# A transformer layer with sparse and window attention on 8 cores: dealing out the attention's work items in a new order

## The chip, the cores and the metric

The kernel runs on the 8 cores of one Trainium2 chip. Each core runs the same program on its own share of the queries and there is no exchange between cores. The time is that of the device, in microseconds (us), of the slowest core. The spans and granted clocks are those of the profiled execution; everything read from its trace is from core 5, the slowest.

## The reference

One layer over a sequence of 16384 tokens with a model width of 1024. `u = rms_norm(x)`, then `u @ w_in` gives queries, keys, values and gates of two attentions:

- **NSA**: 8 query heads in 2 groups, head size 64. Three branches share the queries: *cmp* (keys and values compressed from blocks of 32 tokens at stride 16 by a two-layer gelu network), *sel* (the 16 best blocks of 64 tokens for each query, chosen by the sum of the cmp probabilities over the block), and *win* (the last 512 tokens). sel and win add a relative-position bias, and each branch is weighted by a sigmoid gate.
- **SWA**: 8 query heads in 2 groups, window of 128, with a sink term in the softmax.

```
sc = q·kc * scale;  pc = softmax(sc where cmp_end <= t);  oc = pc @ vc
ps[block] = sum over heads and over the cmp positions of the block of pc      # block scores
idx = top16(ps, with the first and the two current blocks forced)
o_s = softmax(q·k[idx] * scale + bias) @ v[idx]
o_w = softmax(q·k_win * scale + bias, within 512) @ v_win
h = x + rms_norm((sig(ga)*(o_a @ w_up_nsa) + sig(gb)*(o_b @ w_up_swa)) @ w_out)
out = h + rms_norm(relu(rms_norm(h) @ w_mlp_in)**2 @ w_mlp_out)
```

## The kernel before

The sequence is 128 chunks of 128 queries. A core owns 16 of them, j = 0 to 15, chunk 8j + c for core c, so that chunk j of every core sees 8(j+1) key tiles of 128 tokens. Four stages follow each other, each closed by `end_stage`, at which all engines wait for all others.

**Stage A** (`stage_a`, 0 to 452 us) computes the keys and values of the whole sequence on every core, in 32 blocks `tb` of 512 tokens. SP loads 2 MB of x for each block in two halves (`load`, L385). ACT squares it, PE sums the squares, ACT makes the factor, DVE writes the normalized `uT` (L494), and PE projects it (L566, L576, L581, L595). SP's queue also stores: the normalized own chunks to `uo_d` (L419), the keys and values for the compression to `kcnT` and `vcnT` in pieces of 128 blocks (L393, rows of 256 B), the own chunks' window tiles as six DMAs for each j (L403 to L406), and it loads the block indicators into partitions 64 to 126 of the keys (L424). SP handles these in the order of the code, so a load of x stands behind the stores ahead of it.

**Stage C** (`stage_c`, 452 to 567) makes the queries of the own chunks and compresses keys and values. The inputs of the compression come back from scratch through POOL's queue, `x2_load` (L681): two DMAs for each of four operands, rows of 2 KB, 2 MB for each operand. Operand 0 is asked for at the start, 1 after 24 of 32 query tiles, 2 after all 32 and behind the weights of the value network, 3 after the first four `hidden` blocks.

**Stage D** (`stage_d`, 567 to 1967) is the attention. Its unit is the **pair**: up to two key tiles of one pass, 128 x 512 scores each (4 heads x 128 queries). For pair q, PE computes the scores into `psS[q % 2]` (`scores`, L1002, and for biased tiles a second matmul that adds the bias, L1004), ACT takes the exponential of the pair in one instruction (L955), and PE multiplies by the values into a bank `psO` (`values`, L1020, 4 matmuls of 65 columns for each tile). PE's order is written out: scores(q+2), values(q), then the extra work placed after pair q. scores(q+2) waits for the exponential of pair q, as they share a buffer. The pairs of a **pass** (one branch, one chunk j, one group g) run one after the other, and `psO` has two banks that change with each pass. There are 1296 pairs in 128 passes:

- cmp(j, g): j//2 + 1 tiles, the last one masked by a second matmul; win(j, g): 5 tiles, all biased, the fifth alone in a pair of half width; swa(j, g): 2 tiles, both biased. These are the **local** passes.
- sel(j, g): 8(j+1) tiles, of which the last 8 (4 pairs) are biased ("near"), the first 8j are not ("far"). All keys are visited, and those of blocks that weren't chosen are masked by 62 extra rows of the score matmul, which come from `pick` and `trb`.

`AttnPlan.block(j)` puts the six local passes of chunk j+1 ahead of sel(j, 0) and sel(j, 1). `put` places by hand, after a certain pair of a certain pass, the work of DVE and PE: `norm` (division by the sums and accumulation), `band` (block sums of the cmp probabilities by matmul against a 0/1 matrix of up to 256 columns, two halves for each group, L1040, then DVE scales them, L1102 to L1111), `pick` (top 16 on DVE), `trb` (the mask transposed on PE, copied into the query operand `QA` by DVE), `fcopy` and `fin` (output cast, transposed, stored). DVE copies each finished bank out (L1134) and a chain of small instructions follows. The probabilities of cmp lie in `PC`; ACT may overwrite them once the band matmuls of the pass before have run. In POOL's queue 96 DMAs cast the weights of the last stage into scratch, one after each of the first 96 passes (L881).

**Stage E/F** (`stage_ef`, 1967 to 2707) computes gates, projections and the MLP in 8 blocks of 256 tokens. The normalized chunks come back from `uo_d` (`u_load`, L1225), rows of 512 B, beside 12 MB of weights.

Of the kernel before, what the change touches and what calls it, by code (L numbers as in the profile page):

```python
# [20 lines left out]
EB = 256  # L21
# [27 lines left out]
class Pass:  # L49
# [3 lines left out]
    def __init__(self, idx, kind, j, g, n, p0):  # L53
        self.idx, self.kind, self.j, self.g, self.n, self.p0 = idx, kind, j, g, n, p0
        self.npair = (n + 1) // 2
        self.last = p0 + self.npair - 1
        self.then = [[] for _ in range(self.npair)]

    def width(self, pi):
        return min(2, self.n - 2 * pi)  # L60

# [8 lines left out]

class AttnPlan:


    def __init__(self):
        self.passes, self.pairs, self.by = [], [], {}
        self.ch = [Chunk(j) for j in range(NOWN)]
        for j in range(-1, NOWN):
            self.block(j)
        last = self.by["sel", NOWN - 1, 1]
        self.put(last, last.npair - 1, Work("norm", last), Work("fcopy", j=NOWN - 1),  # L80
                 Work("fin", j=NOWN - 1, half=0), Work("fin", j=NOWN - 1, half=1))
        self.band_of, self.trb_of, self.fin_of, normed = {}, {}, {}, set()
        nn = nm = 0
        for ps in self.passes:
            assert ps.idx < NOT or ps.idx - NOT in normed
            for w in [w for ws in ps.then for w in ws]:
                if w.kind == "norm":
                    normed.add(w.ps.idx)
                elif w.kind == "fin":
                    w.no, nn = nn, nn + 1  # L90
                    self.fin_of[w.j, w.half] = w.no
                elif w.kind in ("band", "trb"):
                    w.no, nm = nm, nm + 1
                    if w.kind == "band":
                        self.band_of[w.ps.j, w.ps.g, w.half] = w.no
                    else:
                        self.trb_of[w.j, w.g] = w.no

    def run(self, kind, j, g, n):
        ps = Pass(len(self.passes), kind, j, g, n, len(self.pairs))  # L100
        self.passes.append(ps)
        self.by[kind, j, g] = ps
        self.pairs += [(ps, pi) for pi in range(ps.npair)]
        return ps

    def put(self, ps, pi, *work):
        ps.then[min(pi, ps.npair - 1)] += work

    def block(self, j):

        k, put = j + 1, self.put
        if k < NOWN:
            c, w, s = [], [], []
            for g in range(2):
                c.append(self.run("cmp", k, g, self.ch[k].nct))
                w.append(self.run("win", k, g, 5))
                s.append(self.run("swa", k, g, 2))
            put(w[0], 0, Work("band", c[0], half=0))
            if j >= 1:
                put(w[0], 1, Work("norm", self.by["sel", j - 1, 1]))  # L120
            put(w[0], 2, Work("band", c[0], half=1))
            if j >= 1:
                put(s[0], 0, Work("fcopy", j=j - 1))
            if j == 0:
                put(w[0], 1, Work("pick", self.by["cmp", 0, 0]))
                put(s[0], 0, Work("pick", self.by["cmp", 0, 1]))
            put(c[1], 0, Work("norm", c[0]))
            put(w[1], 0, Work("band", c[1], half=0))
            put(w[1], 1, Work("norm", w[0]))
            put(w[1], 2, Work("band", c[1], half=1))  # L130
            if j == 0:
                put(c[1], 0, Work("trb", j=0, g=0))
                put(w[1], 0, Work("trb", j=0, g=1))
            put(s[1], 0, Work("norm", s[0]))
            if j == -1:
                put(s[1], 0, Work("norm", c[1]), Work("norm", w[1]), Work("norm", s[1]))
        if j < 0:
            return
        S = [self.run("sel", j, g, self.ch[j].nkt) for g in range(2)]
        if k == NOWN:  # L140
            put(S[0], 1, Work("norm", self.by["sel", j - 1, 1]))
            put(S[0], 3, Work("fcopy", j=j - 1))
            put(S[1], 2, Work("norm", S[0]))
        if j >= 1 and k == NOWN:
            put(S[0], 6, Work("fin", j=j - 1, half=0))
            put(S[0], 8, Work("fin", j=j - 1, half=1))
        if k < NOWN:
            put(S[0], 3, Work("norm", c[1]))
            put(S[0], 5, Work("norm", w[1]))
            put(S[0], 7, Work("norm", s[1]))  # L150
            put(S[0], 9, Work("pick", c[0]))
            put(S[0], 14, Work("pick", c[1]))
            put(S[1], 1, Work("norm", S[0]))
            put(S[1], 2, Work("trb", j=k, g=0))
            if j >= 1:
                put(S[1], 4, Work("fin", j=j - 1, half=0))
            put(S[1], 6, Work("trb", j=k, g=1))
            if j >= 1:
                put(S[1], 8, Work("fin", j=j - 1, half=1))


def build():
# [18 lines left out]
    indic = inp("indic", [63, S], BF16)  # L181
# [9 lines left out]
    band_in = inp("band", [128, 8, 256], BF16)  # L191
# [21 lines left out]
    kw_d = scratch("kw_d", [64, 16, 2, 640])  # L213
    vw_d = scratch("vw_d", [128, 16, 5, 2, 65])
    k2_d = scratch("k2_d", [64, 16, 2, 256])
    v2_d = scratch("v2_d", [128, 16, 2, 2, 65])
# [21 lines left out]
    with root:  # L238
# [7 lines left out]
        uE0 = KC[:].rearrange("p g (a n) -> p (g a) n", n=EB)  # L246
# [26 lines left out]
        band = sbP("band", [128, 8, 256], BF16)  # L273
        ident = sbP("ident", [128, 128], BF16)
# [16 lines left out]
        uq = [x[:].rearrange("p k n -> p (k n)").bitcast(BF16).rearrange("p (k n) -> p k n", k=8) for x in xq]  # L291
# [5 lines left out]
        def query(n, p_q):  # L297

            hp, ob = QT[n]
            for kc in range(8):  # L300
                mm = PE.matmul(p_q[:], WQ[hp // 4][:, kc, 128 * (hp % 4):128 * (hp % 4) + 128], uq[ob // 2][:, kc, 512 * (ob % 2):512 * (ob % 2) + 512],
                               start=(kc == 0), stop=(kc == 7))
            mm.then_inc(q_mm, 1)


        def stage_a():
# [7 lines left out]
            uT = [uTw[:, 4096 * i:4096 * i + 4096].rearrange("p (k n) -> p k n", k=8) for i in range(2)]  # L314
# [3 lines left out]
            kst = [sbA(f"kst{i}", [128, 640], BF16) for i in range(2)]  # L318
            k2st = [sbA(f"k2st{i}", [128, 256], BF16) for i in range(2)]
# [7 lines left out]
            def group(i, tb):  # L327


                if i == 0:  # L330
                    return 2 * (tb // 4) + 1, 128 * (tb // 4), tb % 4
                m = (tb + 2) // 4
                return 2 * m, max(0, 128 * m - 64), tb - max(0, 4 * m - 2)
# [1372 lines left out]
```

## Time and profile before

| | |
|---|---|
| Time, three runs | 2707.09, 2707.11 and 2827.58 us, median 2707.11 |
| Profiled execution | 2709.25 us, span of the slowest core 2707.4 us |
| Spans of the 8 cores | 2682.4 to 2707.4 us, clock 0.979 to 0.982 |
| PE busy | 2433.4 us (90%), 23408 matmuls |
| ACT busy | 1694.9 us (63%) |
| DVE busy | 916.6 us (34%) |
| POOL busy | 87.1 us (3%) |
| Chain that ended last | PE 50%, ACT 29% (28% the exponential, L955), DMA 6%, issue 6%, DVE 5%, SP's queue 4% |

Busy PE is not PE at its peak: the ends of matmuls are modelled and overlap. The chain of waits follows the work that ended last back to what released it. A row of the timeline gives the start, the length, the engine, the line, the operation and, in brackets, how long the engine stood idle before it and who ended that. A merged row (x26) covers 26 instructions without a gap over 0.15 us between them.

### The profile page before, as it was taken

Reading aid. Unit: us, or ns where it says so; the run is one execution under the profiler, and the core shown is the slowest. Engines: PE = TensorE matmul, PEld = TensorE weight load, DVE = VectorE, ACT = ScalarE, POOL = GpSimd, SP = SyncE. Lnnn points to the kernel's source line nnn. Section 1 sums busy time; section 2 is a strip of 40 time slices with the busy share of each in tenths; the row PEclk is TensorE's granted clock in tenths of the full one; section 3 lists DMA queues with packets and bytes.
Section 4 is the critical chain, followed back from the end, with each engine's and each line's share of the span. In section 5 each row is a group of like instructions: output and inputs, shape, how many; then the busy total and the mean of one; then the engine's idle time right before and its main releaser. Section 6 shows DMA issues by size and latency. Waiting matters only on the chain.

```text
span 2707.4 us, 62941 instructions; the slowest of 8 cores (2682.4 to 2707.4 us)
## 1 busy us (share of the span) xinstructions
PE 2433.4 (90%) x23408; PEld 1632.5 (60%) x23408; DVE 916.6 (34%) x2319; ACT 1694.9 (63%) x1892; POOL 87.1 (3%) x178
## 2 busy tenths in 40 slices
PE   6998998977888888988988888888879979999998
PEld 3554554434555555555555555555468868888887
DVE  4766663145533332303212030300014552232222
ACT  4454451135789999999898989899924423333222
POOL 0000000110000000000000000000000000000000
PEclk9999999988999999999999999999989989999999
DMA  8899987945432332303100000000173342011000
GB/s 222 232 242 235 237 244 171 206 78 79 73 60 51 52 52 42 53 15 48 31 9 16 10 16 10 7 5 6 71 249 106 110 161 105 32 44 52 32 17 32
DMA packets 218627, 237.95 MB, mean 88 GB/s; under 512 B 110544, under 2 KB 193616, under 8 KB 209216
## 3 DMA queue, kind: packets, MB, share of 16 engines
q1 hardware_dynamic: 189200, 169.91, 22.2%
q0 software_dynamic: 29056, 63.85, 12.5%
q8 instruction: 200, 3.28, 0.5%
q14 instruction: 91, 0.75, 0.1%
q10 hardware_dynamic: 80, 0.16, 0.0%
HBM read 223.22 MB, written 73.20 MB: 109 GB/s over the span
## 4 chain that ended last, share of the span: by engine, by line
PE 50%; ACT 29%; DMA 6%; issue 6%; DVE 5%; SPq 4%; ACTq 1%; DVEq 0%; POOL 0%; POOLq 0%
ACT PT L955 28%; PE psS L1002 6%; PE pG L1386 6%; PE pZ L1409 4%; PE pU L1409 4%; PE pG L1300 4%; PE psS L1004 3%; DMA xq<-xb 3%; PE pU L1386 3%; PE psO L1020 3%; PE p_v L595 2%; PE pZ L1325 2%; SPq L403 2%; PE pU L1312 2%; PE psM L1040 1%
## 5 line engine op out<-in xcount | busy, mean ns | idle before, releaser
L955 ACT ACTIVATE PT<-psS 128x1024 bf16<-128x1024 f32 x1216 | 1164.7, 1012 | 126.3 <-PE psS L1004 97.5
L1002 PE MATMUL psS<-QA,KT 127*128 127x512 bf16 (+1 forms) x2176 | 668.2, 378 | 108.4 <-ACT PT L955 72.9
L1020 PEld LDWEIGHTS psO<-VAf,PT 128*128 128x128 bf16 x8704 | 410.4, 97 | 273.7 <-issue 23.8
L1020 PE MATMUL psO<-VAf,PT 128*128 128x65 bf16 x8704 | 443.8, 194 | 10.1 <-DVE OT L1134 7.0
L1134 DVE COPY OT<-psO 128x260 f32<-128x260 f32 x128 | 54.8, 428 | 813.9 <-PE psO L1020 803.5
L1002 PEld LDWEIGHTS psS<-QA,KT 127*128 127x128 bf16 (+1 forms) x2176 | 148.9, 96 | 212.2 <-issue 191.0
L494 DVE SCALAR_TENSOR_TENSOR uTw<-xq,gn,rs 128x512 bf16<-128x512 f32 x256 | 172.5, 746 | 134.7 <-ACT rs L459 127.8
L450 ACT ACTIVATE WQ<-xq 128x2048 bf16<-128x2048 f32 x64 | 121.2, 1911 | 116.4 <-DMA xq<-xb 115.0
L1575 DVE TENSOR_TENSOR GH<-yT 128x512 bf16<-128x512 bf16 x128 | 54.4, 425 | 316.5 <-ACT yT L1491 316.5
L1386 PE MATMUL pG<-u,W1m 128*128 128x256 bf16 x1376 | 158.5, 273 | 0.0
L1004 PE MATMUL psS<-uTw,ident 128*128 128x512 bf16 x384 | 149.5, 389 | 0.0
L1386 PEld LDWEIGHTS pG<-u,W1m 128*128 128x128 bf16 x1376 | 134.6, 98 | 15.6
L1409 PE MATMUL pU<-GH,KT 128*128 128x256 bf16 x1024 | 114.4, 273 | 0.0
L1409 PE MATMUL pZ<-GH,KT 128*128 128x256 bf16 x1024 | 114.4, 273 | 0.0
L595 PE MATMUL p_v<-WV,uTw 128*128 128x128 bf16 (+3 forms) x1024 | 111.5, 267 | 0.0
L1409 PEld LDWEIGHTS pZ<-GH,KT 128*128 128x128 bf16 x1024 | 100.2, 98 | 11.6
L1409 PEld LDWEIGHTS pU<-GH,KT 128*128 128x128 bf16 x1024 | 100.2, 98 | 11.6
L1419 ACT ACTIVATE GH<-pG 128x512 bf16<-128x512 f32 x64 | 38.2, 597 | 106.1 <-PE pG L1300 105.9
L1491 ACT ACTIVATE yT<-pG 128x512 bf16<-128x512 f32 x86 | 51.4, 597 | 83.9 <-PE pG L1386 80.9
L546 PE MATMUL p_st<-WQ,ones 128*128 128x512 bf16 x256 | 66.8, 400 | 39.6 <-ACT WQ L450 39.6
L595 PEld LDWEIGHTS p_v<-WV,uTw 128*128 128x128 bf16 x1024 | 83.4, 98 | 19.8
L1523 DVE TENSOR_TENSOR tE<-pU,GH 128x512 f32<-128x512 f32 x64 | 44.0, 688 | 138.3 <-PE pU L1312 138.1
(216 smaller groups left out, 2808.1 us busy)
## 6 DMA issues: line engine op xcount, KB each, us to landing
xq<-xb SPq DMA_DIRECT2D x64, 1024.0 KB, 10.5
w_d<-w_m POOLq DMA_DIRECT2D x64, 256.0 KB, 4.9
xoE<-xT_own SPq DMA_DIRECT2D x8, 1024.0 KB, 5.7
W1m<-w_d POOLq DMA_DIRECT2D x2, 4096.0 KB, 25.0
ht_d<-xoE SPq DMA_DIRECT2D x8, 1024.0 KB, 5.4
KT<-w_d POOLq DMA_DIRECT2D x2, 4096.0 KB, 13.1
QA<-qn_d SPq DMA_DIRECT2D x88, 64.0 KB, 2.5
xoE<-ht_d SPq DMA_DIRECT2D x5, 1024.0 KB, 5.9
```

What stands on the lines that cost most here:

```text
L450: ACT.activation(sq[:, 4 * h:4 * h + 4, :], xt[s][:, 4 * h:4 * h + 4, :], AF.Square).then_inc(squared, 1)
L494: DVE.scalar_tensor_tensor(uT[s][:, kc, :], xt[s][:, kc, :], gn[:, 0, kc:kc + 1], rs[s][:], ALU.mult, ALU.mult).then_inc(u_done, 1)
L546: mm = PE.matmul(p_st[:], ones[:], sq[:, kc, :], start=(kc == 0), stop=(kc == 7))
L595: mm = PE.matmul(pv, u[:, kc, 128 * t4:128 * t4 + 128], WV[:, kc, 0:w], start=(kc == 0), stop=(kc == 7))
L955: ACT.activation(probs(ps, pi), psS[q % 2][:, 0:ps.width(pi), :].rearrange("p a c -> p (a c)"), AF.Exp).then_inc(exp_done, 1)
L1002: mm = PE.matmul(psS[q % 2][:, h2, :], lhsT, rhs, start=True, stop=not biased)
L1004: mm = PE.matmul(psS[q % 2][:, h2, :], ident[:], bias, start=False, stop=True)
L1020: mm = PE.matmul(psO[ps.idx % 2][:, 65 * h:65 * h + 65], pr[:, h2 * 512 + 128 * h:h2 * 512 + 128 * h + 128], v, start=(i == 0 and h == 0), ...
L1134: DVE.tensor_copy(OT[ps.idx % NOT][:].rearrange("p h e -> p (h e)"), psO[ps.idx % 2][:, 0:260]).then_inc(evacuated, 1)
L1300: mm = PE.matmul(pG[n % 2][:, a, :], Wg[:, kc, a, fc * 128:(fc + 1) * 128], uE[eb % 2][:, kc, :], start=(kc == 0), stop=(kc == 7))
L1386: mm = PE.matmul(pH[n % 3][:, b, :], W1m[:, kc, hc * 128:(hc + 1) * 128], u2[:, kc, :], start=(kc == 0), stop=(kc == 7))
L1409: mm = PE.matmul(pF[m % 2][:, b, :], W2m[m // 2][:, hc, c0:c0 + 128], hid[:, hc, :], start=(hc == 0), stop=(hc == 31))
```

## The change

In stage D the order of the pairs changes. `spread` deals the local pairs of (j+1, g), then the near pairs of sel(j, g), out evenly between the far pairs of sel(j, g). Passes are thus open two at a time, and there are three `psO` banks, given out by `banks()`; `psN` is gone and the output transposes of `fin` use `psM`. `order_work()` replaces the places written by hand: it goes through the pairs and places ready work by urgency against a credit of 0.46 for each tile, at most one item with PE work after a pair, and for j > 2 none when pair q+2 isn't far. The block sums use a 0/1 matrix of 33 columns for each cmp tile (32 blocks and one more that the next tile shares): for all but the last tile two matmuls, of 32 columns and of 1. Their scale is the reciprocal that `norm` of the cmp pass has computed, so two small DVE instructions of each half go and `band` waits for that `norm`. `PC` is split between the two groups while j < 8. POOL's casts follow every 12 pairs.

In scratch, `uo_d`, `kcnT` and `vcnT` are laid out by runs: what one store writes is contiguous for each partition (2 KB and 4 KB). The window tiles go into two tensors with one DMA each. The indicators have 64 rows in place of 63. `uT` and `uE` are read in pieces of 128 columns. `x2_load` reads rows of 256 B, with 16 DMAs for a key operand and 18 for a value operand.

```diff
+def spread(far, others):
+    out, t = [], 0
+    for i, pair in enumerate(others):
+        upto = (i + 1) * len(far) // (len(others) + 1)
+        out += far[t:upto] + [pair]
+        t = upto
+    return out + far[t:]
...
+        first = [local[0, 0], local[0, 1]]
+        self.pairs += first[0][0] + first[1][0] + first[0][1] + first[0][2] + first[1][1] + first[1][2]
+        for j in range(NOWN):
+            for g in range(2):
+                sel = self.run("sel", j, g, self.ch[j].nkt)
+                near = [pair for pair in sel if not pair.far]
+                beside = sum(local.get((j + 1, g), []), [])
+                self.pairs += spread(sel[0:4 * j], beside + near)
...
+            credit = min(credit + 0.46 * pair.width, 1.0)
+            biased = q + 2 < len(self.pairs) and not self.pairs[q + 2].far and ps.j > 2
+            while todo and (credit > 0 or end):
+                can = [w for w in todo if ready(w) and (w.kind not in ("band", "trb", "fin") or (not biased and last_pe + 1 <= q) or end)]
...
+                place(min(can, key=urgency))
...
-    kcnT = scratch("kcnT", [128, 16, 1024])
-    vcnT = scratch("vcnT", [128, 16, 1024])
+    kcnT = scratch("kcnT", [128, 8, 16, 128])
+    vcnT = scratch("vcnT", [128, 9, 16, 128])
...
-    uo_d = scratch("uo_d", [128, 8, 2048])
+    uo_d = scratch("uo_d", [128, 16, 8, 128])
...
-                        for g in range(2):
-                            SP.dma_start(out=kw_d.ap()[:, j, g, :], in_=kst[b][64 * g:64 * g + 64, :]).then_inc(own_out[b], 16)
-                            SP.dma_start(out=k2_d.ap()[:, j, g, :], in_=k2st[b][64 * g:64 * g + 64, :]).then_inc(own_out[b], 16)
-                        SP.dma_start(out=vw_d.ap()[:, j], in_=vst[b][:]).then_inc(own_out[b], 16)
-                        SP.dma_start(out=v2_d.ap()[:, j], in_=v2st[b][:]).then_inc(own_out[b], 16)
+                        SP.dma_start(out=ko_d.ap()[:, j], in_=kst[b][:]).then_inc(own_out[b], 16)
+                        SP.dma_start(out=vo_d.ap()[:, j], in_=vst[b][:].rearrange("p t g e -> p (t g e)")).then_inc(own_out[b], 16)
...
-                src = (kcnT, vcnT)[kv].ap()[64 * g:64 * g + 64].rearrange("p (ul b) n -> p b ul n", b=2)
+                src = (kcnT, vcnT)[kv].ap()[64 * g:64 * g + 64].rearrange("p m (ul b) n -> p m b ul n", b=2)
                 for b in range(2):
-                    POOL.dma_start(out=X2[i][64 * b:64 * b + 64], in_=src[:, b]).then_inc(x2_in[i], 16)
+                    dst = X2[i][64 * b:64 * b + 64]
+                    if kv == 0:
+                        for ul in range(8):
+                            POOL.dma_start(out=dst[:, ul].rearrange("p (m n) -> p m n", n=128), in_=src[:, :, b, ul]).then_inc(x2_in[i], 16)
+                    else:
+                        for ul in range(8):
+                            POOL.dma_start(out=dst[:, ul, 64:960].rearrange("p (m n) -> p m n", n=128), in_=src[:, 1:8, b, ul]).then_inc(x2_in[i], 16)
+                        POOL.dma_start(out=dst[:, :, 0:64], in_=src[:, 0, b, :, 0:64]).then_inc(x2_in[i], 16)
+                        POOL.dma_start(out=dst[:, :, 960:1024], in_=src[:, 8, b, :, 0:64]).then_inc(x2_in[i], 16)
...
-            psO = [psD(f"psO{i}") for i in range(2)]
-            psN, psM = psD("psN"), psD("psM")
+            psO = [psD(f"psO{i}") for i in range(3)]
+            psM = psD("psM")
...
-                for ps in plan.passes:
-                    if ps.idx < len(casts):
-                        POOL.wait_ge(o_done, ps.last + 1)
+                for n, (dst, src, cast_done) in enumerate(casts):
+                    POOL.wait_ge(o_done, 12 * n + 12)
...
                         if w.kind == "band":
-                            for i in range(w.ps.n):
+                            for i in reversed(range(w.ps.n)):
+                                last = i == w.ps.n - 1
+                                n = ns - 32 * i if last else 32
                                 for a in range(2):
...
-                                    mm = PE.matmul(psM[:, 256 * a:256 * a + ns], PC[:, i, h * 128:(h + 1) * 128], band[:, i, 0:ns],
+                                    mm = PE.matmul(psM[:, c0:c0 + n], pc, sums[:, min(i, 1), 0:n],
+                                                   start=(last and a == 0), stop=(last and i == 0 and a == 1))
+                                    if not last:
+                                        mm = PE.matmul(psM[:, c0 + 32:c0 + 33], pc, sums[:, min(i, 1), 32:33],
+                                                       start=False, stop=(i == 0 and a == 1))
...
-                    chained(DVE.tensor_scalar(r2, psM[:].rearrange("p (a c) -> p a c", a=2)[:, :, 0], 1e-30, None, ALU.max))
-                    chained(DVE.reciprocal(r2, r2))
```

## Rows read from the trace of the kernel before

**Rows 1.** Windows, stages: length, busy (x) PE PEld DVE ACT POOL; clock, DMA, GB/s.
```profile
0.00:452.00 452.00, 396.71 (x2464) 219.51 (x2464) 279.39 (x514) 196.01 (x195) 19.58 (x52) 0.98 0.87 228
452.00:567.00 115.00, 112.05 (x576) 50.38 (x576) 15.92 (x26) 21.69 (x32) 10.59 (x17) 0.97 0.73 159
567.00:1967.00 1400.00, 1219.94 (x14038) 738.68 (x14034) 379.75 (x1267) 1237.64 (x1299) 54.31 (x104) 0.98 0.21 38
1967.00:2707.00 740.00, 704.71 (x6336) 623.90 (x6336) 241.50 (x512) 239.56 (x366) 2.66 (x5) 0.98 0.26 86
```
**Rows 2.** Chain of waits, stage A: start us, length us, what.
```profile
36.53 2.21 PE p_v L595 x32
...
60.03 2.21 PE p_v L595 x32
...
255.51 9.77 SPq L403
...
395.92 2.21 PE p_v L595 x32
```
**Rows 3.** Timeline, end of stage A: start, length, what, idle before it.
```profile
435.61 10.05 SPq L393 DMA_DIRECT2D vcnT<-band  x1
...
452.17 5.21 PE L301 MATMUL p_q<-xq,WQ 128*128 128x512 bf16 x16 [11.39 <-SPq L259]
```
**Rows 4.** Windows, one store of an output half in stage D (columns as rows 1).
```profile
1644.00:1648.00 4.00, 3.84 (x54) 2.49 (x52) 1.83 (x3) 4.00 (x5) 0.00 (x0) 1.00 0.16 37
```
**Rows 5.** Stage C: timeline of an operand's load, and waits (total, times, longest).
```profile
489.02 1.40 POOL L681 DMA_DIRECT2D xq<-kcnT  x2 [11.36 <-PE p_h L301]
...
PE p_h L755 <- DMA xq<-vcnT: 2.8, 1, 2.8
```
**Rows 6.** Line 653, loads of the network's weights with a cast.
```profile
DMA to landing us min/median/max: 11.4/15.0/18.6
```
**Rows 7.** Timeline of ACT, stage D.
```profile
1618.51 14.41 ACT L955 ACTIVATE PT<-psS 128x1024 bf16<-128x1024 f32 x15 [0.25 <-PE psO L1020]
1633.26 2.14 ACT L955 ACTIVATE PT<-psS 128x1024 bf16<-128x1024 f32 x2 [0.33 <-PE psS L1004]
...
1717.08 52.68 ACT L955 ACTIVATE PT<-psS 128x1024 bf16<-128x1024 f32 x55 [1.39 <-PE psS L1002]
1770.09 2.14 ACT L955 ACTIVATE PT<-psS 128x1024 bf16<-128x1024 f32 x2 [0.33 <-PE psS L1004]
1772.44 20.27 ACT L955 ACTIVATE PT<-psS 128x1024 bf16<-128x1024 f32 x21 [0.21 <-PE psS L1004]
```
**Rows 8.** Timeline of PE, stage D, from far pairs to near pairs.
```profile
1632.07 0.38 PE L1002 MATMUL psS<-QA,KT 126*128 126x512 bf16 x1
...
1632.94 0.40 PE L1020 MATMUL psO<-VAf,PT 128*128 128x65 bf16 x8
1633.18 0.38 PE L1002 MATMUL psS<-QA,KT 126*128 126x512 bf16 x1
```
**Rows 9.** Timeline of PE: block sums of 8 tiles, and 32 one-column matmuls.
```profile
1566.08 1.80 PE L1040 MATMUL psM<-band,PC 128*128 128x240 bf16 x16
...
502.11 0.94 PE L786 MATMUL p_c<-posc,WQ 128*128 128x1 bf16 x32
```
**Rows 10.** Timeline of ACT: first exponential of stage D and the last two.
```profile
570.95 0.60 ACT L955 ACTIVATE PC<-psS 128x512 bf16<-128x512 f32 x1
...
1956.10 2.14 ACT L955 ACTIVATE PT<-psS 128x1024 bf16<-128x1024 f32 x2 [0.21 <-PE psS L1004]
```
**Rows 11.** Windows, the start of stage D (columns as rows 1).
```profile
592.00:617.00 25.00, 15.07 (x113) 7.59 (x111) 14.11 (x59) 9.07 (x11) 2.58 (x5) 0.73 0.55 88
```
**Rows 12.** Groups by line: busy, mean ns | idle. Mask added, operand in four pieces.
```profile
L1004 PE MATMUL psS<-cmpm,ident 128*128 128x512 bf16 x32 | 12.4, 387 | 0.0
```
**Rows 13.** Timeline, first blocks of stage E/F.
```profile
1989.21 9.88 PE L1300 MATMUL pG<-uE,KT 128*128 128x256 bf16 x64 [5.99 <-DMA uE<-uo_d]
...
2014.95 3.25 PE L1300 MATMUL pG<-KC,KT 128*128 128x256 bf16 x16 [4.50 <-DMA KC<-uo_d]
```

More of the change, by code:

```diff
@@ L49, with __init__ @@
 class Pass:
-    def __init__(self, idx, kind, j, g, n, p0):
-        self.idx, self.kind, self.j, self.g, self.n, self.p0 = idx, kind, j, g, n, p0
+    def __init__(self, kind, j, g, n):
+        self.kind, self.j, self.g, self.n = kind, j, g, n
         self.npair = (n + 1) // 2
-        self.last = p0 + self.npair - 1
-        self.then = [[] for _ in range(self.npair)]
+        self.p0 = self.last = self.bank = self.before = self.no = None
     def width(self, pi):
         return min(2, self.n - 2 * pi)
+class Pair:
+    def __init__(self, ps, pi):
+        self.ps, self.pi = ps, pi
+        self.width = ps.width(pi)
+        self.far = ps.kind == "sel" and 2 * pi < 8 * ps.j
+        self.then = []
 class Work:
@@ L68, in __init__ @@
         self.no = None
+def spread(far, others):
[5 more added lines that the diff above has]
+    return out + far[t:]
 class AttnPlan:
+    COST = dict(norm=1.2, band=0.6, pick=2.0, trb=1.0, fcopy=1.0, fin=0.5)
     def __init__(self):
-        self.passes, self.pairs, self.by = [], [], {}
         self.ch = [Chunk(j) for j in range(NOWN)]
-        for j in range(-1, NOWN):
-            self.block(j)
@@ L79, in __init__ @@
[L79 to L83, printed above, removed]
-        for ps in self.passes:
[L85 to L113, printed above, removed]
-            for g in range(2):
[L115 to L159, printed above, removed]
@@ new lines, in __init__ @@
+        self.by, self.passes, self.pairs = {}, [], []
+        local = {(k, g): [self.run("cmp", k, g, self.ch[k].nct), self.run("win", k, g, 5), self.run("swa", k, g, 2)]
+                 for k in range(NOWN) for g in range(2)}
+        first = [local[0, 0], local[0, 1]]
[6 more added lines that the diff above has]
+                self.pairs += spread(sel[0:4 * j], beside + near)
@@ new lines, in __init__, with run, banks @@
+        self.banks()
+        self.order_work()
+    def run(self, kind, j, g, n):
+        ps = Pass(kind, j, g, n)
+        self.by[kind, j, g] = ps
+        return [Pair(ps, pi) for pi in range(ps.npair)]
+    def banks(self):
+        free, users = [0, 1, 2], [None] * 3
+        ended = []
+        for q, pair in enumerate(self.pairs):
+            ps = pair.ps
+            pair.start = ps.p0 is None
+            if pair.start:
+                ps.p0, ps.left, ps.bank = q, ps.npair, free.pop(0)
+                ps.before, users[ps.bank] = users[ps.bank], ps
+                self.passes.append(ps)
+            ps.left -= 1
+            pair.stop = ps.left == 0
+            if pair.stop:
+                ps.last, ps.no = q, len(ended)
+                ended.append(ps)
+                free.append(ps.bank)
+        self.ended = ended
@@ L418, in sp @@
                         SP.wait_ge(u_done, 8 * (tb + 1))
[L419 removed]
+                        SP.dma_start(out=uo_d.ap()[:, j], in_=uT[1][:, 3]).then_inc(uo_out, 16)
                     if tb:
@@ L981, in scores @@
                         PE.wait_ge(exp_done, q - 1)
-                    for h2 in range(ps.width(pi)):
+                    for h2 in range(pair.width):
                         i = 2 * pi + h2
@@ L1027, in pe @@
                 scores(1)
-                for ps, pi in plan.pairs:
-                    if ps.p0 + pi + 2 < len(plan.pairs):
-                        scores(ps.p0 + pi + 2)
-                    values(ps, pi)
-                    for w in ps.then[pi]:
+                for q, pair in enumerate(plan.pairs):
+                    if q + 2 < len(plan.pairs):
+                        scores(q + 2)
+                    values(q)
+                    for w in pair.then:
                         if w.kind == "band":
```

287 lines of the change are left out of this document (180 added, 107 removed).

## The prediction

> **What bounds the kernel now.** I read the stages first, then in each the waits that end last. The sum is made against the profiled execution: 2709.25 us, a span of 2707.4 and 1.85 around it. The median of the runs is 2.1 below it. A measurement of this kernel can tell about 2% (54 us) from no change.
>
> Four stages end with all engines [rows 1]. In stage A PE is busy for 397 of 452 us, and where it isn't, the chain goes through SP's queue and loads of x: SP sat for 9.77 us in issuing one store [rows 2]. One block takes (60.03 - 36.53)/2 = 11.75 us when nothing is late. From block 0 to block 28 that makes 329.0; it took 359.4, so 30 us are late loads [rows 2]. At the end all engines wait 11.4 us for SP, which needed 10.05 for one store [rows 3]. Stage C is bound by PE, which once waits for an operand, 2.8 us [rows 5]. Stage D is the body: ACT 1238 of 1400. Its pace is in the timeline of ACT: 55 pairs in 52.68 us, (52.68 - 1.02)/54 = 0.957 a pair, without a gap [rows 7]. 1248 full pairs at 0.957 and 48 of half width at 0.54 (0.60 less the same overlap [rows 10]) are 1220 us. The exponentials run from 570.95 to 1958.24 [rows 10], 1387 us. So **167 us of stage D are not ACT's**, and only these can the new order win. Stage E/F is PE's, 705 of 740.
>
> **Stage A.** uo_d and the two compression stores go from rows of 256 B to 2 and 4 KB: 1024 and 2048 packets for each become 128, and six DMAs for each j become two. What 256 B cost: 512 such packets in the 4 us shown are 0.16 x 4 x 16 / 512 = 20 ns each [rows 4]. For two blocks 3072 fewer are 3.8 us of all 16 engines, less some 2 us for the same bytes in long rows: 7% of 23.5 us. More important is that SP no longer sits behind long lists, as 9.77 and 10.05 show. Of the 30 us of late loads I take 20 back (all cores read x at once, so some lateness stays; bounds 5 and 30), of the end 10 of 11.4 (bounds 5 and 11): **-30**. DVE, PE and ACT do the same here; uT is now read in pieces of 128 columns. A matmul whose operand comes in four pieces took 387 ns, a plain one 380 [rows 8, 12], so I take nothing.
>
> **Stage C.** Each operand of 2 MB goes from 1024 packets of 2 KB to 8192 (9216 for values) of 256 B, and POOL issues 16 or 18 DMAs at 0.70 us [rows 5], 11 to 13 us in place of 1.4. Operands 0 and 1 have 50 and 28 us of PE work ahead of them, which hides this. Operands 2 and 3 don't: the DMAs are busy for 0.73 of the stage [rows 1] and PE already waited 2.8 us for operand 2 [rows 5]. At 20 ns a packet an operand is 8192 x 20/16 = 10 us of data, about its issue time. Upper bound for POOL's queue: the 2048 packets of 512 B with a cast landed in 11.4 us [rows 6], 89 ns each. I take 20 ns, as no conversion happens here, and **+4** (bounds 0 and, by the 89 ns, far more; see the rivals). The block-sum matrix shrinks from 512 KB to 17, which helps a little.
>
> The Trainium skill, DMA: Bandwidth & Descriptors, section Specifications, says that transfers below 512 B miss line rate by read-modify-write. The stores agree: their rows of 256 B moved 256/20 = 13 GB/s for each engine. By the page the change is right in stage A and wrong in stage C, where the same bytes move at the low rate; the page gives the slower rival its direction.
>
> **Stage D.** Here lies the choice. PE needs for a far pair 0.43 of scores and 0.24 of values, 0.67 us; for a near pair 1633.18 - 1632.07 = 1.11 [rows 8]. ACT needs 0.957. On average PE could carry near pairs among far ones. But scores(q+2) can't start before the exponential of q has ended, and there are two buffers. Follow rows 7 and 8: the last far exponentials start 0.957 apart and end at 1632.92, the one before at 1631.96. PE starts the first near scores at 1632.07, has issued them at 1632.94, and ACT starts on them at 1633.26: 1.30 us from the end of exponential q to the start of q+2, where ACT has 0.90 us of work between. The loss is **0.39 us for a near pair that stands alone**, though PE was idle before it. Four in a row lose 0.95 in all (1770.09 is 0.38 late, the 23 pairs to 1792.71 are 0.93 late [rows 7]), 0.24 each, since the second and the fourth overlap. PE's spare time under far pairs can't be saved up: it sits behind the wait for the buffer.
>
> Dealt out by `spread`, pairs 0 to 53 hold local chunks 0 to 2, sel 0 and sel 1. Of the 1242 pairs after them 190 have both tiles biased, all but 4 alone between others; 38 are of half width, 14 are cmp pairs with a mask. Losses after:
> - biased pairs, 190 x 0.39 = 74 us;
> - half pairs: their neighbour's chain is 1.30 less the bias matmuls' 0.43, 0.87 us, behind 0.54 of exponential: 38 x 0.39 = 15;
> - masks: 14 x 0.18 = 3;
> - block sums: 16 matmuls of 240 columns took 1.64 net of drain; now 4c - 2 of at most 33 for c tiles at 0.94/32 = 0.03 us [rows 9], 0.9 for c = 8 and 0.3 for c = 3. A far pair leaves 0.33 before the next scores are due. Over all c: 10;
> - the other items of PE, at the 0.25 that one now costs ACT [rows 7], about 30: 7.
>
> That is 109. Pairs 0 to 53 are mostly biased, so PE-bound at 1.11 at full clock; before, the start ran at a granted clock of 0.73 [rows 11] (between the two levels of 1.2 and 2.4 GHz; PE stood idle in it often). They have 47 us of ACT's work; I take 75, a loss of 28 (bounds 18 and 45), as the sel passes no longer stand behind `pick` and POOL's casts no longer fall one after each short pass. After: 109 + 28 = 137 in place of 167: **-30** (bounds -90 and +10). Hidden and costed at nothing: two of DVE's small instructions per half (DVE is busy 380 of 1400); three banks in place of two; the casts, the last at pair 1152 of 1296, before stage E/F asks; SP's loads for j + 2, which wait for pick(j, 1) but have a whole sel pass of cover. If DVE were late, PE would wait for a bank at a pass's start; that is part of the upper bound.
>
> **Stage E/F.** uE comes in rows of 4 KB where it came in rows of 512 B beside the weights' long ones. PE waited 5.99 and 4.50 us for it [rows 13]; **-9** (bounds -4 and -10.5).
>
> Sum: -30 + 4 - 30 - 9 = -65, so 2644 for the profiled execution and **2642 us** for the median.
>
> **The rivals.**
> 1. *Forecast*, 2590 to 2668: isolated biased pairs cost what rows 7 show. Chance 0.55.
> 2. *PE's spare time is used.* If a near pair between far ones cost ACT nothing, 74 + 15 + 3 us go and D wins 122: 2707 - 35 - 122 = 2550. PE's sum per far and near pair, 1.78 us, under ACT's 1.91 speaks for it, the 0.33 us gap at every first near pair against it [rows 7]. The Trainium skill, Perfetto Trace Analysis, section Engine Utilization, holds that regimes with different bounds may gain from being interleaved. By that rule this rival is the likeliest; the trace shows a buffer wait in between. Chance 0.12.
> 3. *Dealing out wins nothing in D*, as more isolated near pairs (16 us more than in rows of four), PE items in front of near scores and DVE's order at the start eat what the local phases gave: 2707 - 35 = 2672, inside 2%. Chance 0.25.
> 4. *Slower: small rows in POOL's queue.* At 89 ns [rows 6] an operand takes 8192 x 89/16 = 46 us. They queue: operand 0 to 50 us after the stage's start, weights to 62, 1 to 112, weights to 125, 2 to 175, 3 to 226; with the last 16 us of matmuls stage C takes 242 in place of 115: 2642 + 123 = 2765, slower by 2.1%. It decides from some 35 ns a packet, where operand 2 comes later than PE can use it. For it: PE already waits for operand 2, so nothing is left to hide more [rows 5]. Against: the cast packets read 1 KB each, so 89 ns is mostly bytes. Chance 0.08.
>
> **How the numbers follow.** The time is that of the forecast. Range 2585 to 2682: it takes in the forecast, rival 3 and the near side of 2 and leaves out 4 and the far side of 2. Faster by over 2% means below 2653: rival 2 and 0.43 of the forecast's 0.55, and a little of 3: 0.57. Slower by over 2%: 0.06. The rest 0.37.
>
> **What would show it.** Stage A ends at 415 to 430 us and SP shows no issue of 9 us. In stage C each x2 load shows 16 or 18 issues, PE waits 3 to 10 us for operand 2. In D the ACT timeline shows a gap of 0.33 before nearly every near pair and none of over a microsecond, as the 1.39 ahead of the 55 pairs now [rows 7]; exponentials span about 1357 us. If the gaps before isolated near pairs are missing, rival 2 holds; if stage C is longer than 150 us, rival 4; if ACT waits for values or PE for DVE's copies of banks, rival 3.

## The result and the profile after

The kernel after takes 2677.9 us (median of 4 runs, 2673.0 to 2683.3), the kernel before 2707.1 in the same series: ratio 0.9895, 95% interval 0.9874 to 0.9915. That is 29 us or 1.05% less, inside the 2% that a measurement tells from no change. The forecast was 65 us less; the time lies at the upper end of the range. The profiled execution took 2683.28 us, its span is 2681.7. Some executions show a lower granted clock on one die and take some per cent longer; medians and ratios here are of the others.

Windows of the kernel after, core 5, cut where the stages change (columns as in rows 1): A, C, D, its end, E/F.

```profile
0.00:426.00 426.00, 394.18 (x2464) 219.94 (x2464) 279.40 (x514) 194.77 (x196) 23.02 (x52) 0.99 0.89 242
426.00:550.00 124.00, 113.36 (x586) 50.94 (x586) 18.52 (x34) 23.56 (x34) 57.22 (x86) 0.94 0.76 145
550.00:1926.00 1376.00, 1177.67 (x14454) 713.34 (x14454) 357.96 (x1122) 1235.79 (x1298) 52.47 (x100) 1.00 0.22 38
...
1935.00:2681.70 746.70, 705.01 (x6336) 624.13 (x6336) 241.54 (x512) 239.29 (x366) 2.66 (x5) 0.97 0.27 85
```

Against rows 1 and 10, both on core 5:

| term | forecast | measured on core 5 | mean of the eight cores |
|---|---|---|---|
| stage A | -30 | 452.2 to 426.0: **-26** | 439.6 to 420.9: -19 |
| stage C, to the first exponential | +4 | 118.8 to 124.0: **+5** | 120.2 to 123.7: +3.5 |
| exponentials of stage D | -30 | 1387.3 to 1376.1: **-11** | 1384.0 to 1376.8: -7 |
| stage E/F | -9 | 740.1 to 746.2: **+6** | 741.9 to 742.9: +1 |

With rounding at the seams the third column makes the 25.7 us by which the span of core 5 is shorter. In the mean the cores won 21. Core 5 had the longest stage A before, 452.2 us where the others had 431.4 to 443.9, so part of what it won in A and D is not won elsewhere.

**Stage A** came near its forecast on core 5. The timeline of PE, same matmuls as in rows 2, then the start of stage C with the idle time before it, as in rows 3; between them the longest issue left in SP's queue:

```profile
35.48 2.38 PE L655 MATMUL p_v<-WV,uTw 128*128 128x128 bf16 x32
...
376.67 2.38 PE L655 MATMUL p_v<-WV,uTw 128*128 128x128 bf16 x32
...
426.04 5.30 PE L365 MATMUL p_q<-xq,WQ 128*128 128x512 bf16 x16 [4.35 <-SPq L322]
...
416.86 5.92 SPq L464 DMA_DIRECT2D ko_d<-kst  x1
```

28 blocks took 341.2 us where 329 is the pace without lateness: 12 us late, 30 before. So 18 of the 20 us came back, and at the end 7 of the 10, since SP still needs 5.92 us for one store. No run separates the longer rows from the smaller number of DMAs, so which of the two did it stays open.

**Stage C**: POOL issues the 16 pieces of an operand in 10.8 us, where two took 1.4 [rows 5], and PE waits for operand 2. A value operand takes 20 DMAs (8 + 1 + 1 for each half), not the 18 named ahead of the prediction, and POOL issues them from 479.20 to 493.2, 14 us.

```profile
462.99 10.85 POOL L744 DMA_DIRECT2D xq<-kcnT  x16 [11.37 <-PE p_h L365]
...
479.20 5.85 POOL L747 DMA_DIRECT2D xq<-vcnT  x8
...
492.59 0.99 POOL L749 DMA_DIRECT2D xq<-vcnT  x1
...
515.14 6.03 PE L823 MATMUL p_h<-xq,WQ 128*128 128x512 bf16 x19 [7.68 <-DMA xq<-vcnT]
```

7.68 in place of 2.8 is the +5. Whether the longer issue or the short rows made it was not tried. Stage C is far from the 242 us that rival 4 made of 89 ns a packet.

**Stage D.** Near pairs first. ACT's timeline, near pairs every fourth and every fifth, each at the head of a group:

```profile
1306.74 4.42 ACT L1028 ACTIVATE PT<-psS 128x1024 bf16<-128x1024 f32 x5 [0.33 <-PE psS L1078]
1311.48 3.89 ACT L1028 ACTIVATE PT<-psS 128x1024 bf16<-128x1024 f32 x4 [0.32 <-PE psS L1076]
1315.74 3.85 ACT L1028 ACTIVATE PT<-psS 128x1024 bf16<-128x1024 f32 x4 [0.37 <-PE psS L1078]
1320.01 2.94 ACT L1028 ACTIVATE PT<-psS 128x1024 bf16<-128x1024 f32 x3 [0.41 <-PE psS L1078]
```

From here on "near pair" stands for any of the 190 pairs with both tiles biased among pairs 54 to 1295. From 1315.74 to 1320.01 are 4.27 us for four pairs, 3.83 at 0.957 each: 0.44 lost, 0.39 forecast. Then the place where block sums fall. ACT's timeline around chunk 13's first sums:

```profile
1412.42 0.59 ACT L1028 ACTIVATE PC<-psS 128x512 bf16<-128x512 f32 x1
1413.41 2.94 ACT L1028 ACTIVATE PT<-psS 128x1024 bf16<-128x1024 f32 x3 [0.40 <-PE psS L1076]
1416.65 1.02 ACT L1028 ACTIVATE PT<-psS 128x1024 bf16<-128x1024 f32 x1 [0.30 <-PE psS L1076]
1419.53 4.85 ACT L1028 ACTIVATE PT<-psS 128x1024 bf16<-128x1024 f32 x5 [1.85 <-PE psS L1078]
```

The last one starts 1.85 us late; a near pair's own 0.40 is in it. PE and DVE in the same stretch say why: PE's second half sum stands behind the pair next to the first one, and waits until DVE has read the first half out of psM, which DVE does only after a normalization.

```profile
1415.25 0.23 PE L1117 MATMUL psM<-band,PC 128*128 128x32 bf16 x3
...
1415.91 0.59 PE L1076 MATMUL psS<-QA,KT 127*128 127x512 bf16 x2
1416.34 0.41 PE L1093 MATMUL psO<-VAf,PT 128*128 128x65 bf16 x8
1417.70 0.23 PE L1117 MATMUL psM<-band,PC 128*128 128x32 bf16 x3 [0.95 <-DVE score L1188]
...
1418.35 0.38 PE L1076 MATMUL psS<-QA,KWj 126*128 126x512 bf16 x1
...
1417.10 0.45 DVE L1188 SCALAR_TENSOR_TENSOR score<-psM,inv,score 128x224 f32<-128x224 f32 x1
```

The two sums (0.65 us each), the wait of 0.95 and the near scores after them are more than one pair of ACT's work covers. The waits of PE over 600 to 1926 us (total, times, longest) show a second such thing, the output's transposes (line 1133), which the plan puts one pair after DVE's copies:

```profile
PE psM L1133 <- DVE oab L1233: 11.9, 13, 1.4
...
PE psM L1117 <- DVE score L1188: 9.4, 14, 1.3
```

I put the 1296 exponentials beside the order of the pairs and summed the idle time before each, with 0.06 for each gap (without one an exponential starts 0.06 before the last has ended). Exponentials 54 to 1295:

| lost to | forecast | measured |
|---|---|---|
| near pairs, 190 at 0.40 | 74 | 76 |
| half pairs, 38 | 15 | 16 |
| masks | 3 | 1.5 |
| block sums | 10 | **22** |
| output's transposes | | **17** |
| mask's transposes, rest | 7 with the row above | 3 |
| pairs 0 to 53 | 28 | 21 |
| sum | 137 | 156.5 |

**Stage E/F.** PE's timeline, same loads as rows 13:

```profile
1958.27 9.23 PE L1378 MATMUL pG<-uE,KT 128*128 128x256 bf16 x64 [7.11 <-DMA uE<-uo_d]
...
1987.91 3.57 PE L1378 MATMUL pG<-KC,KT 128*128 128x256 bf16 x16 [9.05 <-DMA KC<-uo_d]
```

16.2 us where rows 13 had 10.5, and rows 13 are not typical: the two waits together came to 9.1 to 14.2 us on the eight cores before (mean 12.1) and 7.6 to 16.2 after (mean 12.8). No core is without such a wait; some 5 of the 6 us on core 5 are spread between cores.

### The profile page after: what moved, and what is told of

The parts are those of the page before. It is cut to its first block, busy times and chain, and to the rows that moved or that the text cites. A ratio compares the mean times of both kernels' runs of the same rounds, so it can differ in the third digit from the quotient of the medians.

```text
span 2681.7 us, 63580 instructions; the slowest of 8 cores (2667.4 to 2681.7 us)
## 1 busy us (share of the span) xinstructions
PE 2391.8 (89%) x23856; PEld 1609.4 (60%) x23856; DVE 900.8 (34%) x2191; ACT 1693.6 (63%) x1892; POOL 135.4 (5%) x242
## 4 chain that ended last, share of the span: by engine, by line
PE 57%; ACT 25%; issue 7%; DMA 5%; DVE 4%; ACTq 1%; POOL 1%; SPq 0%; DVEq 0%; POOLq 0%
ACT PT L1028 23%; PE psS L1076 10%; PE pG L1464 6%; PE pZ L1487 4%; PE pU L1487 4%; PE psS L1078 4%; PE pG L1378 4%; PE p_v L655 3%; PE pU L1464 3%; PE psO L1093 2%; DMA xq<-xb 2%; PE pZ L1403 2%; PE p_vcn L626 2%; PE p_st L606 2%; PE p_ks L626 2%
## 5 line engine op out<-in xcount | busy, mean ns | idle before, releaser
L1028 ACT ACTIVATE PT<-psS 128x1024 bf16<-128x1024 f32 (+1 forms) x1216 | 1168.8, 1010 | 129.5 <-PE psS L1078 87.6
L516 ACT ACTIVATE rs<-p_st,epst 128x512 f32<-128x512 f32 x32 | 22.0, 687 | 124.7 <-PE p_st L606 124.7
## 6 DMA issues: line engine op xcount, KB each, us to landing
W1m<-w_d POOLq DMA_DIRECT2D x2, 4096.0 KB, 25.7
```

Of the source, the lines that this page charges most:

```text
L1028: ACT.activation(probs(q), psS[q % 2][:, 0:pair.width, :].rearrange("p a c -> p (a c)"), AF.Exp).then_inc(exp_done, 1)
```

## The experiments

All are edits to the kernel after, whose exponentials span 1376.1 us. Ratios are to the kernel before.

### d_order

```diff
-                self.pairs += spread(sel[0:4 * j], beside + near)
+                self.pairs += beside + sel
```

> Only the order of the pairs in stage D goes back: the local pairs of chunk j+1 stand in a row, then the far pairs, then the near ones in a row. Banks, block sums, layouts stay as in the kernel after. Exponentials span 1376.1 us in the kernel after. Theory (a near pair that stands alone costs ACT 0.40 us, one in a row of four 0.24, as PE's spare time ahead of it can't be used; and PE's items cost most in front of near scores): 190 x 0.16 = 30 us less, and part of the 22 us for block sums, so 1335 to 1348 us, the kernel about 2642. Rival (dealing out is what won the 11 us in stage D): the exponentials go back to 1387 or more, the kernel to 2689 or more.

2722.3 us, ratio 1.0071 (1.0056 to 1.0087); exponentials 1426.0. The rival was nearer on the time, but for a reason that neither named. Near pairs in a row of four lost 0.98 a row (18 rows without other work beside them), 0.24 each, as said. The loss is where PE stands behind DVE. Waits of PE, 600 to 1960 us:

```profile
PE psM L1127 <- DVE oTs L1239: 30.6, 13, 3.4
PE psM L1127 <- DVE Mtok L1204: 26.9, 12, 2.7
```

Line 1127 is the mask's transposes: 64 us of idle ACT follow their 27 places, and 19 the output's. Local pairs in a row give DVE four normalizations, two block sums and a `pick` in one heap, and the plan sends PE to fetch the results three pairs later. A near pair right behind a half pair loses 0.89, 38 times. So dealing out seems to pay by giving DVE time, not by hiding near scores; the next run puts that to the test.

### d_rows_late

```diff
-                self.pairs += spread(sel[0:4 * j], beside + near)
+                self.pairs += beside + sel
-                return done("pick", w.j, w.g, by=3) and ...
+                return done("pick", w.j, w.g, by=6) and ...
-            return done("fcopy", w.j, by=1) and ...
+            return done("fcopy", w.j, by=4) and ...
```

> d_order again (local pairs in a row, near pairs in a row), but the mask's transposes come at least six pairs after pick in place of three, and the output's four pairs after their copies in place of one. Theory (d_order lost 64 us around 27 mask transposes and 19 around the output's because PE waited for DVE, while its near pairs cost only 0.16 each): most of these 83 us go, the exponentials take 1345 to 1385 us in place of 1426. Rival (DVE is behind for so long in the local rows that a later place doesn't help): above 1400.

Exponentials 1381.8; 2679.7 us, ratio 0.9899 (0.9878 to 0.992). The mask's 64 us fell to 2; the output's grew to 36, since its transposes now ask for psM right behind each other and behind other items:

```profile
PE psM L1133 <- DVE oTs L1239: 31.1, 13, 3.4
```

Of the 50 us that d_order lost, 44 came back by distance alone; they were PE's waits for DVE. Against d_fin below, which has the same distance for the output, the rows are still 16 to 17 us longer.

### d_nearrow

```diff
-                self.pairs += spread(sel[0:4 * j], beside + near)
+                self.pairs += spread(sel[0:4 * j], beside) + near if j > 3 else spread(sel[0:4 * j], beside + near)
```

> From chunk 4 on the four near pairs of a selected pass stand in a row at its end; local pairs stay dealt out. Theory: 96 near pairs at 0.24 in place of 0.40 are 15 us less of exponentials, and the block sums stand in front of fewer near scores, 5 to 8 us more: 1353 to 1361 us in place of 1376. Rival (spreading near pairs pays): 1376 or longer.

Exponentials 1373.1; 2672.2 us, ratio 0.9882 (0.9868 to 0.9895). Only 3 us less: the rows of four lost 0.96 each, as expected, which saves 15 us, but block sums now took 32 us in place of 22 and the output's transposes 20 in place of 17, as the plan set more halves side by side. The price of a near pair was right, the price of what it makes room for was not.

### d_nobias

```diff
-                            biased = i >= ch[j].near0
+                            biased = False
```

> The matmul that adds the bias to the near tiles of the selected passes is left out (near tiles are not masked then, and their scores lack the distance bias); the order stays. Theory (an isolated near pair costs ACT 0.40 us because its scores take 0.87 us of PE in a ring of two buffers): the 120 or so near pairs of the selected passes cost nothing, 48 us of exponentials less, and some of the 26 us behind block sums: 1310 to 1330 in place of 1376. Rival (the gap comes from the exchange between the engines or from the change of operand and not from the second matmul): under 15 us less.

This kernel leaves out the bias and mask of those tiles, so its output is not the layer's. Its profiled execution took 2627.5 us. Exponentials 1333.6, 42.5 us less. Of exponentials 54 to 1295, 112 belong to near pairs of selected passes: they lost 47.3 us in the kernel after and 0.6 here. The local pairs keep their bias and lost the same 46 and 47. So the gap is the second matmul's. That it shows because there are only two buffers is read from the order of the waits; the number of buffers was not varied. The losses behind block sums hardly moved (25.8 after 26.1). But 24 of the 25 near pairs behind such a sum are window pairs, which keep their bias here, so this run doesn't say what part near scores have in them.

### d_guard

```diff
-            biased = q + 2 < len(self.pairs) and not self.pairs[q + 2].far and ps.j > 2
+            biased = any(not nx.far for nx in self.pairs[q + 2:q + 4]) and ps.j > 2
```

> An item of PE is also kept from the place right in front of a near pair's scores (pair q + 3), not only from behind them (q + 2). Theory: 25 near pairs behind a block sum lose 0.98 us each where the others lose 0.35, so the 25 items cost up to 16 us; kept away, they land in front of far pairs at 0.17 to 0.2 each: 10 to 16 us less (1360 to 1366). Rival (the sums cost what they cost wherever they stand): 1374 to 1378.

Exponentials 1360.3 (core 1; 1361.2 on core 5); 2658.4 us, ratio 0.9847 (0.9813 to 0.988). The size came, for the larger part from another cause. In chunks 13 to 15 the rule had by chance pulled the two halves of each sum apart, and a gap of 1.5 to 2.75 us became two of 0.2 to 0.4. In chunks 10 to 12 it had put them side by side in front of far pairs, and they lost 0.54 to 1.0 there. What counts most is the neighbour among the sums. What stands behind counts too: in chunks 10 to 12 the first halves lost 0.70 to 0.98 us in front of window pairs in the kernel after, whose own price is 0.40, and 0.03 to 0.13 in front of far pairs here. That is not all of the gain: summed over the exponentials behind each item on core 5, block sums lost 8 us less and the output's transposes 6 to 7 less, and PE's waits fell for both, from 9.4 to 4.5 us for DVE's scores and from 11.9 to 7.1 for its copies.

### d_apart

```diff
-                ... and (w.kind not in ("band", "trb", "fin") or (not biased and last_pe + 1 <= q) or end)]
+                ... and (w.kind not in ("band", "trb", "fin") or (not biased and last_pe + (3 if ps.j > 3 else 1) <= q) or end)]
```

> From chunk 4 on two items of PE stand at least three pairs apart in place of one; the rule on near pairs stays as it is in the kernel after. Theory, read from the gaps by pair: the two halves of a block sum stand behind neighbouring pairs there, the second waits for DVE to have read the first, and the pair behind both comes 2.0 to 2.75 us late for eight tiles, 1.5 to 1.85 for seven, 0.6 to 1.0 for four to six; in d_guard halves that had come apart cost 0.3 to 0.4 each, whatever pair stood next. 10 to 14 us less of exponentials: 1362 to 1366. Rival (what d_guard gained came from keeping items from the place in front of near scores): under 5 us, 1371 or more.

Exponentials 1359.5 (core 5); 2656.8 us, ratio 0.9825 (0.9778 to 0.9871). ACT at the pairs of the fence with the 1.85 us above:

```profile
1392.42 0.60 ACT L1028 ACTIVATE PC<-psS 128x512 bf16<-128x512 f32 x1
1393.33 2.94 ACT L1028 ACTIVATE PT<-psS 128x1024 bf16<-128x1024 f32 x3 [0.31 <-PE psS L1076]
1396.57 3.05 ACT L1028 ACTIVATE PT<-psS 128x1024 bf16<-128x1024 f32 x3 [0.30 <-PE psS L1076]
1399.81 2.94 ACT L1028 ACTIVATE PT<-psS 128x1024 bf16<-128x1024 f32 x3 [0.19 <-PE psS L1076]
```

0.30 and 0.19 for the two halves. PE's waits for DVE's scores fell from 9.4 to 1.2 us, and all block sums together lost 10.5 us: the 10 of the forecast, which had priced every half as if it stood alone. d_apart and d_guard gained nearly the same, 17 and 15 us on core 5, but not by one cause alone: of d_apart's some 12 are block sums and 3 the output's transposes.

### d_fin

```diff
-            return done("fcopy", w.j, by=1) and ...
+            return done("fcopy", w.j, by=4) and ...
```

> The output transposes on PE come at least four pairs after the copies that they read, instead of one. Theory: PE waits 14.8 us in 13 waits for DVE's copies and ACT loses 17 us around the 30 sets of transposes; without that wait a set costs ACT 0.25 or less: 9 to 12 us less of exponentials (1364 to 1367), the kernel 2666 to 2669. Rival (the wait lies in PE's spare time): no change, 1374 to 1378.

The exponentials took 1364.6 us on core 5, 11.5 less than on core 5 of the kernel after, and 10.9 less in the mean of the eight cores (the profile's slowest core, core 4, shows 1369.3, for 1378.1 before the edit); 2664.4 us, ratio 0.9867 (0.9829 to 0.9906). That is the 9 to 12 expected. PE's wait for the copies fell to one of 3.3 us at the very end, and some sets now waited for psM instead (4.0 us for the mask's copy, 2.2 for the first output half).

### e_512

```diff
-                    SP.dma_start(out=uE[eb % 2][:], in_=uo_d.ap()[:, 2 * eb:2 * eb + 2]).then_inc(uE_in[eb % 2], 16)
+                    for c in range(8):
+                        SP.dma_start(out=uE[eb % 2][:, c // 4, 2 * (c % 4):2 * (c % 4) + 2, :],
+                                     in_=uo_d.ap()[:, 2 * eb + c // 4, 2 * (c % 4):2 * (c % 4) + 2, :]).then_inc(uE_in[eb % 2], 16)
...
```

PE's wait for the semaphore is changed to match.

> The uE loads of stage E are cut into eight DMAs with rows of 512 B (1024 packets for a block, as in the kernel before), with nothing else changed. Rival theory (many short packets get a larger share of the DMA engines beside the weights' long ones, and so the wider rows cost stage E/F 6 us): PE's two waits for uE go back to some 6 and 4.5 us from 7.1 and 9.1. Theory (the row's width does nothing here, only the bytes ahead of it): 7 and 9 stay, or grow a little for SP's seven more issues of 0.6 us.

2681.0 us, ratio 0.9899 (0.9884 to 0.9915). Its slowest core, PE, and SP's issue of the first of the two loads:

```profile
1949.49 9.89 PE L1380 MATMUL pG<-uE,KT 128*128 128x256 bf16 x64 [3.77 <-DMA uE<-uo_d]
...
1980.09 3.57 PE L1380 MATMUL pG<-KC,KT 128*128 128x256 bf16 x16 [9.36 <-DMA KC<-uo_d]
...
1929.72 15.82 SPq L1304 DMA_DIRECT2D uE<-uo_d  x8
```

The two waits divide the time differently from core to core, and only their sum says something: 13.1 us here, and 13.1 to 17.0 on the eight cores, mean 15.2. With rows of 4 KB they were 7.6 to 16.2, mean 12.8. So short rows do not take the waits back, as the rival had it; they came out 2 us longer. The run is not clean, since SP also sat 15.82 us in issuing the first of these loads and 28.11 in the second, where the kernel after needs 0.60 and 1.11. With rows of 512 B in one DMA, as in the kernel before, the mean was 12.1. In the experiments on stage D, which leave these loads as they are in the kernel after, it was 7.7 to 10.9. A gain of a few us by wide rows is thus not excluded; the 9 of the forecast are.

### e_held

```diff
                 POOL.wait_ge(wuo_cast, 16 * 16)
+                POOL.wait_ge(uE1_in, 16)
                 POOL.dma_start(out=KTf[:, S:2 * S]...
...
                 POOL.wait_ge(w1_cast, 32 * 16)
+                POOL.wait_ge(uE0_in, 32)
```

> In stage E, POOL issues the load of the 4 MB of up and output weights only once the second uE block has landed, and the 8 MB of W1m only once the third has. Theory (uE lands late because it shares the DMA engines with weights in flight, whatever its rows): the waits of 7.11 and 9.05 us for uE go. The first weights land some 20 us after 1943 instead of after 1936, and PE wants them 23 us after the stage's start, so a new wait of 0 to 5 us; W1m is not wanted for another 250 us. Stage E/F 746 less 11 (range 5 to 16), so 730 to 741 us. Rival (the load is late by its own, from its issue or from the other cores' traffic): the waits stay within 3 us of 7 and 9 and the weights' wait is added.

2668.4 us, ratio 0.9855 (0.9834 to 0.9876). Stage E/F took 731.9 to 737.4 us on the eight cores in place of 735.4 to 747.0 (mean 734.4 for 742.9; in six of the experiments on stage D, where the weights aren't held back, the means are 737.2 to 741.0). Both waits for uE are gone on all of them; the slowest core has two smaller ones:

```profile
1955.40 1.03 PE L1392 MATMUL pU<-oE,KT 128*128 128x256 bf16 x8 [1.76 <-DMA KT<-wuo_d]
...
1987.81 1.87 PE L1392 MATMUL pU<-oE,KT 128*128 128x256 bf16 x8 [4.30 <-DMA oE<-obt_d]
```

So uE was late by the weights in flight, and holding them back is worth 3 to 9 us.

### best2

d_apart, d_guard, d_nearrow, d_fin and e_held together.

> Five edits to the kernel after together: near pairs of a selected pass in a row from chunk 4 on; PE's items kept from in front of near scores; items three pairs apart; the output's transposes four pairs behind their copies; the weights of stage E held back behind the uE blocks. By the runs so far: near row 15, block sums 16, output 7 of exponentials, so 1338 (1325 to 1350), and 9 of stage E/F: about 2631 us (2615 to 2645). Rival (the gains lie over each other, as each frees the same spare time of PE): no better than d_guard alone with the 9 of stage E, 2650.

2621.8 us median (2620.7 to 2657.0), ratio **0.9726** (0.9663 to 0.9788), 2.7% faster than the kernel before; against the kernel after, by the two ratios, 0.9726 / 0.9895 = 0.983. Exponentials 1333.7 on core 5, and of PE's waits for DVE there little is left:

```profile
PE psM L1133 <- DVE oab L1233: 3.3, 1, 3.3
PE psM L1133 <- DVE QA L1226: 2.3, 1, 2.3
PE psM L1117 <- DVE score L1188: 1.2, 1, 1.2
```

The gains of stage D added up, on core 5: 16.6 of d_apart, 11.5 of d_fin and the 15 of near pairs in rows are 43, and 42.4 came. What d_nearrow had lost again to block sums and transposes was not lost here.

## Why the prediction was wrong, point by point

- *What bounds each stage*: right. The 1220 us of ACT's own work in stage D stand in both kernels.
- *Stage A, -30*: right on core 5, -26: late loads 18 of 20, the end 7 of 10. In the mean of the cores it was -19. The 30 us of late loads were read on the core where stage A was longest; on the others there was less to win.
- *Stage C, +4*: right in size, +5: PE's wait grew from 2.8 to 7.68 us. The rule that the prediction cites from the Trainium skill, DMA: Bandwidth & Descriptors, section Specifications, that transfers below 512 B miss line rate, has this direction. So has POOL's issue, 14 us for operand 2 where it was 1.4, and no run tells them apart. The 18 DMAs of a value operand are 20.
- *Stage D, near and half pairs at 0.39 each, four in a row 0.24 each*: right, 0.40, 0.42 and 0.24. d_nobias shows that the second matmul makes the gap. The Trainium skill, Perfetto Trace Analysis, section Optimization Strategy (the prediction names another section for it), says that interleaving regimes with different busiest engines may improve the time. In this kernel near pairs got dearer by it, 0.40 for 0.24; what became cheaper is PE's waiting for DVE.
- *Stage D, block sums 10*: **failed**, 22. The price of one half was right; the step took 54 sums one by one and put "a far pair leaves 0.33" under each. The plan puts both halves behind neighbouring pairs, they share one psM, and DVE reads it in its own order. d_apart takes the neighbours away and leaves 10.5. The step also put a far pair behind every half; 25 of the 54 stand in front of a near pair, and in chunks 10 to 12 those lose 0.70 to 0.98 us even in d_apart, the near pair's own 0.40 included.
- *Stage D, other items of PE 7*: **failed**, 20, of which 17 are the output's transposes. The prediction took the 0.25 that one costs when its input is ready. The plan asks for them one pair after DVE's copies. The step never asked who PE waits for. d_fin takes 11 back.
- *Stage D, start 28*: 21, inside its bounds.
- *Stage E/F, -9*: **failed**, +6 on core 5 and +1 in the mean. The wait was put down to the width of the rows without anything in the trace that said so; e_512 shows that short rows are not what gives or takes these waits, beyond a few us, and e_held that the weights in flight make them. The rule on arbitration in the Trainium skill, DMA: Bandwidth & Descriptors, section Queues, rings and completion order, has each engine take turns between queues by groups of descriptors. By that, longer rows would carry more bytes a turn. The mean waits, 12.1 us with 512 B before, 12.8 with 4 KB after and 15.2 in e_512, neither show that nor exclude it. Also, rows 13 came from one core, and the two waits spread over 5 us between cores.
- *Rivals*: rival 3 (2672, inside 2%) came nearest, for the causes it names in part: items in front of scores. PE did not wait for DVE's bank copies, which it also named, but for DVE's reads of psM.

The span came out 39 us above its forecast: 19 are stage D (12 block sums, 13 other items, 1 small ones, less 7 at the start), 15 stage E/F, 4 stage A and 1 stage C.

## What to carry over

Price work slotted between the units of a busy engine by its neighbours: two items that share a buffer cost several times what one costs alone (here 1.5 to 2.75 us, with a near pair's own 0.40 in it, against twice 0.2 to 0.4), and an item whose input another engine makes needs as much distance as that engine's queue is long. When a load is late, look at what is in flight beside it before changing its rows; holding back weights that nobody needs yet was worth 3 to 9 us here, wider rows at most a few. And before forecasting from a wait on one core, read the same wait on all of them.

## What the hardware showed

- An operand of 2 MB in 8192 packets of 256 B cost POOL 10.85 us of issue, one in 9216 packets 14 us; PE waited only 5 us more, and the operands with PE work ahead of them cost nothing.
- Eight issues of 64 KB each with rows of 512 B kept SP for 15.82 us at the start of stage E/F, where one issue of the same 512 KB took 0.60.
- One store of 128 rows kept SP for 5.92 us at the end of stage A, though its rows are long now: its own rows don't explain the time. What fills the queue then was not tried.
- Between the eight cores of one execution stage E/F differs by up to 12 us in the kernel after (735.4 to 747.0) with the same PE work; with the weights held back it was 5.5 in one execution (731.9 to 737.4). What sets each core's share was not tried.
